# Memory attention: probabilities divided before they are turned, weighted sums computed already turned

### What does this kernel compute?

```python
def _memory_cross_attention(xn, mem, mem_g, w_mq, w_mkv, w_mo):
    b, s, _ = xn.shape                                   # s = 512, 64 rows on each core
    m = mem.shape[1]                                     # 256
    q = (xn @ w_mq).reshape(b, s, H_MEM, MEM_HD)         # 4 heads of 128
    kv = (_rmsnorm(mem, mem_g) @ w_mkv).reshape(b, m, H_MEM, 2 * MEM_HD)
    k, v = kv[..., :MEM_HD], kv[..., MEM_HD:]
    sc = jnp.einsum('bqhd,bmhd->bhqm', q, k).astype(jnp.float32) * (MEM_HD ** -0.5)
    p = jax.nn.softmax(sc, axis=-1).astype(v.dtype)
    o = jnp.einsum('bhqm,bmhd->bqhd', p, v).reshape(b, s, MEM_WIDTH)
    return o @ w_mo

h = h + _hybrid_mixer(...)                               # two attentions of 8 heads each
h = h + _memory_cross_attention(_rmsnorm(h, g_q), mem, g_kv, w_mq, w_mkv, w_mo)
h = h + _swiglu(_rmsnorm(h, g_ffn), w_gate, w_up, w_down)  # 1024 -> 2816 -> 1024
return _rmsnorm(h, final_norm_g)
```

### What does the change do?

VectorE multiplies the exponentials by the reciprocals of their sums right after the scores' step, and the transposes MPT wait for that. MPV makes the values the stationary side (128 columns) and the turned probabilities the moving side (64 columns), with the two halves of the values as the outer loop, so its result is already turned; ScalarE copies it to `mo_t`. The step moT and the tile `mo_nat` are gone, and one constant step of 3 products after MPV replaces those of 3, 2 and 2.

```diff
-STEPS += [("constant", 1, 3), ("MPV",), ("constant", 2, 2), ("moT",), ("constant", 3, 2)]
+STEPS += [("MPV",), ("constant", 1, 3)]
...
-                elif kind == "moT":
+                elif kind == "MPV":
                     src = full(step)
                     act.activation(mo_t[:, :, :], src[:, 0:256].rearrange("p (h n) -> p h n", h=2),
                                    ACT.Copy).then_inc(read(step, "ACT"), 1)
...
                     dve.tensor_reduce(neg_max[:, 2 * PAIRS:2 * PAIRS + 2], ...)
-                elif kind == "MPV":
                     c = slice(2 * PAIRS, 2 * PAIRS + 2)
-                    dve.wait_ge(*taken(("MS",), "ACT"))
+                    dve.wait_ge(*taken(step, "ACT"))
                     link(dve.reciprocal(row_inv[:, c], row_sum[:, c]))
-                    src = full(step)
-                    dve.tensor_tensor(mo_nat[:, :].rearrange("p (h n) -> p h n", h=2),
-                                      src[:, 0:256].rearrange("p (h n) -> p h n", h=2),
-                                      row_inv[:, c].unsqueeze(2).to_broadcast([P, 2, MEM_HD]),
-                                      ALU.mult).then_inc(read(step, "DVE"), 1)
+                    shares = probs[:, 0, :].rearrange("p (u n) -> p u n", u=2)
+                    dve.tensor_tensor(shares, shares, row_inv[:, c].unsqueeze(2).to_broadcast([P, 2, MEM]),
+                                      ALU.mult).then_inc(mem_shares, 1)
...
-                        pe.wait_ge(*taken(("moT",), "ACT"))
+                        pe.wait_ge(*taken(("MPV",), "ACT"))
...
                 elif kind == "MPT":
                     dst = claim(step)
-                    pe.wait_ge(*taken(("MS",), "ACT"))
+                    pe.wait_ge(mem_shares, 1)
...
                 elif kind == "MPV":
                     dst = claim(step)
                     pe.wait_ge(*taken(("MPT",), "ACT"))
                     for m in range(NM):
                         pe.wait_ge(*taken(("mv", m), "DVE" if m else "ACT"))
-                    for h in range(2):
-                        for m in range(NM):
+                        for h in range(2):
                             for s in range(SIDES):
                                 ss = slice(s * OWN, (s + 1) * OWN)
                                 head = 2 * s + h
-                                mm = pe.matmul(dst[ss, h * P:(h + 1) * P], probs_t[:, 0, 2 * h + m, ss],
-                                               mv[:, m, head * P:(head + 1) * P], start=m == 0, stop=m == NM - 1,
+                                mm = pe.matmul(dst[:, h * P + s * OWN:h * P + (s + 1) * OWN], mv[:, m, head * P:(head + 1) * P],
+                                               probs_t[:, 0, 2 * h + m, ss], start=m + h + s == 0, stop=m == NM - 1,
                                                skip_group_check=True)
                     mm.then_inc(full(step), 1)
-                elif kind == "moT":
-                    dst = claim(step)
-                    pe.wait_ge(*taken(("MPV",), "DVE"))
-                    transposes(dst, [mo_nat[:, h * P:(h + 1) * P] for h in range(2)]).then_inc(full(step), 1)
```

More of the change, by code:

```diff
@@ L123 @@
            "qrT": ("ACT",), "cum": ("ACT", "DVE"), "mixT": ("DVE",), "ssq": ("DVE",), "hT": ("DVE",), "h sum": ("DVE",),
-           "mqT": ("ACT",), "MS": ("ACT", "DVE"), "MPT": ("ACT",), "MPV": ("DVE",), "moT": ("ACT",), "ffT": ("ACT",)}
+           "mqT": ("ACT",), "MS": ("ACT", "DVE"), "MPT": ("ACT",), "MPV": ("ACT",), "ffT": ("ACT",)}
 ADDED = tuple(HALVED)
@@ L424, in build @@
         mq_t = sb("mq_t", [P, 2, P], F32, z + kb)
-        mo_nat = sb("mo_nat", [P, 256], F32, z + 2 * kb)
         mo_t = sb("mo_t", [P, 2, P], F32, z + 3 * kb)
@@ L472, in build @@
         x_hi, x_lo, x_squared, x_summed, own_made = (sem(n) for n in ("x_hi", "x_lo", "x_squared", "x_summed", "own_made"))
-        mem_hi, mem_lo, mem_squared, mem_summed = (sem(n) for n in ("mem_hi", "mem_lo", "mem_squared", "mem_summed"))
+        mem_hi, mem_lo, mem_squared, mem_summed, mem_shares = (sem(n) for n in (
+            "mem_hi", "mem_lo", "mem_squared", "mem_summed", "mem_shares"))
         masks_made, mask_made = sem("masks_made"), sem("mask_made")
```

### What does the profiler show before the change?

The page is one execution under the profiler, slowest core; times in us unless marked ns, Lnnn a source line. Parts: engine busy times, 40 slices in busy tenths (PEclk is TensorE's granted clock), DMA queues, the critical chain, the costliest instruction groups (busy, mean ns, idle before and its releaser), DMA issues.

```text
span 235.7 us, 4454 instructions; the slowest of 8 cores (231.3 to 235.7 us)
## 1 busy us (share of the span) xinstructions
PE 219.5 (93%) x1425; PEld 144.8 (61%) x1425; DVE 87.6 (37%) x171; ACT 76.4 (32%) x159; POOL 23.0 (10%) x57
## 2 busy tenths in 40 slices
PE   7759999986999999999999999998999999999990
PEld 2459988763658568877539977684533333456660
DVE  0159665648156286735634544412200101010101
ACT  2269484252155349422336413221103020100000
POOL 2040002764101000001000110000000000000000
PEclk9976999997999999999999999999999999999997
DMA  6999997276889858996679899999999999999901
GB/s 157 254 328 305 238 290 249 95 196 250 290 219 313 298 138 275 270 336 225 225 222 299 291 300 308 332 337 343 319 322 308 325 329 317 347 334 330 321 40 45
DMA packets 18869, 63.16 MB, mean 268 GB/s; under 512 B 2352, under 2 KB 2352, under 8 KB 18848
## 3 DMA queue, kind: packets, MB, share of 16 engines
q1 hardware_dynamic: 17792, 60.73, 80.9%
q0 software_dynamic: 400, 0.96, 1.9%
q10 hardware_dynamic: 656, 1.20, 1.7%
HBM read 62.62 MB, written 0.26 MB: 267 GB/s over the span
## 4 chain that ended last, share of the span: by engine, by line
PE 80%; DMA 5%; POOL 5%; issue 3%; DVE 3%; ACT 1%; ACTq 1%; POOLq 1%; DVEq 0%
PE bank L1208 34%; PE bank L1200 12%; PE bank L1202 11%; PE bank L1201 11%; DMA x_raw<-in_xt 5%; PE bank L1215 4%; PE bank L1400 2%; PE bank L1441 1%; POOL stat L598 1%; PE bank L1377 1%; PE bank L1413 1%; PE bank L1417 1%; DVE km L985 1%; PE bank L1461 1%; DVE w_halves L915 1%
## 5 line engine op out<-in xcount | busy, mean ns | idle before, releaser
L915 DVE SCALAR_TENSOR_TENSOR w_halves<-w_raw,gains,w_halves 128x512 fp32r<-128x512 f32 (+2 forms) x46 | 28.1, 620 | 23.2 <-ACT w_halves L703 22.9
L703 ACT ACTIVATE w_halves<-w_raw,gains 128x512 fp32r<-128x512 f32 (+2 forms) x46 | 27.7, 612 | 17.8 <-PE bank L1202 16.0
L1200 PE MATMUL bank<-w_halves,xt 128*128 128x296 f32 (+1 forms) x64 | 23.7, 371 | 4.2 <-DVE w_halves L915 4.2
L598 POOL TENSOR_TENSOR stat<-stat,neg_half 128x1 f32<-128x1 f32 (+3 forms) x9 | 6.8, 753 | 174.4 <-DVE stat L1168 93.6
L1202 PE MATMUL bank<-w_halves,xt 128*128 128x296 f32 (+1 forms) x64 | 23.2, 363 | 0.0
L1201 PE MATMUL bank<-w_halves,xt 128*128 128x296 f32 (+1 forms) x64 | 23.1, 362 | 0.0
L1208 PE MATMUL bank<-w_raw,h_t 128*64 128x512 f32 (+2 forms) x88 | 18.3, 529 | 0.0
L1200 PEld LDWEIGHTS bank<-w_halves,xt 128*128 128x128 f32 x64 | 13.1, 205 | 8.0 <-issue 6.8
L1046 DVE SCALAR_TENSOR_TENSOR hidden<-bank,stat,silu 128x512 f32<-128x512 f32 (+1 forms) x3 | 2.1, 706 | 32.8 <-PE bank L1208 32.8
L1202 PEld LDWEIGHTS bank<-w_halves,xt 128*128 128x128 f32 x64 | 13.1, 205 | 1.3
L1201 PEld LDWEIGHTS bank<-w_halves,xt 128*128 128x128 f32 x64 | 13.1, 204 | 1.1
(11 more groups left out here) (256 smaller groups left out, 385.9 us busy)
## 6 DMA issues: line engine op xcount, KB each, us to landing
w_raw<-in_w SPq DMA_DIRECT2D x47, 512.0 KB, 7.9
late_x<-in_w SPq DMA_DIRECT2D x22, 512.0 KB, 8.8
w_raw<-in_w SPq DMA_DIRECT2D x13, 384.0 KB, 14.0
late_halves<-in_w SPq DMA_DIRECT2D x7, 512.0 KB, 13.3
late_mem<-in_w SPq DMA_DIRECT2D x6, 512.0 KB, 15.6
late_vm<-in_w SPq DMA_DIRECT2D x4, 512.0 KB, 11.5
w_raw<-in_w SPq DMA_DIRECT2D x4, 296.0 KB, 8.2
x_raw<-in_xt SPq DMA_DIRECT2D x2, 512.0 KB, 10.1
```

Of the source, the lines that this page charges most:

```text
L598: return pool.tensor_tensor(dst, src, neg_half[:, 0:src.shape[1]], ALU.pow)
L703: act.activation(halves(n)[0], raw(n), ACT.Copy, scale=gains[:, g:g + 1]).then_inc(w_hi, 1)
L915: dve.scalar_tensor_tensor(lo, raw(n), gains[:, g:g + 1], hi.bitcast(F32), ALU.mult, ALU.subtract).then_inc(w_lo, 1)
L1200: pe.matmul(dst, lhs[0], rhs[0], start=first, stop=False, skip_group_check=True)
```

### How fast was the old version?

| | |
|---|---|
| Time, median of 3 runs | 235.89 us (235.81 to 236.8) |
| The profiled execution's own time | 237.48 us |
| Span of the profiled core, the slowest of 8 | 235.7 us (the others from 231.3) |
| TensorE busy | 219.5 us (93%), 1425 instructions |
| TensorE weight loads | 144.8 us (61%) |
| VectorE, ScalarE, GpSimd busy | 87.6 us (37%), 76.4 us (32%), 23.0 us (10%) |
| Mean transfer rate | 268 GB/s, 63.16 MB |
| Granted TensorE clock, mean of the span (this core) | 0.973 |
| Chain that ended last, by engine | PE 80%, DMA 5%, POOL 5%, issue 3%, DVE 3%, ACT 1% |
| Zero products (line 1286) | 23 products, 8.6 us busy |

### What happened to the run time?

New time over old: 0.996, so close to no change.

The changed kernel takes 234.98 us (median of 22 runs, 233.28 to 236.24) where the kernel before takes 235.87 us (22 runs, 234.95 to 236.84). The ratio is 0.996, with a 95% interval of 0.9943 to 0.9978: faster by about 0.9 us, or 0.4%.

What follows compares the result with a forecast made beforehand. TensorE was taken to bound the kernel to its end. Sums ending near 162.9 to 163.1 us, zero products (0.65) and issue gap (0.25) start the projection at about 163.9, 1.1 us earlier: 234.9 us, range 234.2 to 235.7.

Steps and rivals of the forecast that it cites:

- The full-width loads: In the weighted sums: 16 weight loads of 128 columns in place of 64, estimated at 0.11 to 0.13 us each.
- The strongest case for slower: In the weighted sums: loads don't overlap products, sixteen pairs take 4 us, kernel ends near 236.9 us; slower by over 0.5%: 0.07.
- The division ahead: Before the probabilities' transposes: reciprocal and multiplication on VectorE, about 1.1 us, done by 156.4 us, hidden before 157.3 us.
- the three zero products and an issue gap: Between weighted sums and projection: about 0.65 us covering ScalarE's 0.39 us copy, then 0.25 us; projection starts at about 163.9 us.
- 1.1 was forecast: At the output projection's start: about 163.9 us in place of 164.99 us, 1.1 us earlier.
- The gain reached the end in full: From 161 us to the end: a gain should arrive in full, transfers nearly done by 224 us, some 4 us ahead.
- TensorE's only long waits: From the memory's last projection to the end: the only long waits are those the change touches; no size given.

### Why was the prediction right?

**The main cause.** The changed kernel is 0.9 us faster (234.98 against 235.87 us, ratio 0.996, 0.9943 to 0.9978) since the output projection starts 0.98 us sooner behind the eviction of the values. The stretch from the start of ScalarE's eviction of their first half to the projection's first product is 3.64 us where it was 4.62 us, within 0.01 us on all eight cores. The way from the end of the weighted sums to the projection fell from 1.92 to 0.83 us, as the division on VectorE and the two transposes no longer stand in it, and the sums themselves end 0.09 us later. Neither part of the change does this alone. With the turned result but both halves of the values awaited first, the stretch was 4.41 to 4.57 us; with the probabilities still the stationary side and only the first half's products started early, it was 4.19 us. That the time came out at 234.98 us where 234.9 was forecast is in part luck: the measured gain of 0.9 us has an interval of 0.5 to 1.3 us.

**The full-width loads cost what was forecast, and nearly all of it is hidden.** The prediction took 0.11 to 0.13 us for each of the sixteen weight loads of 128 columns, from four transposes in a row. They came every (1.86 - 0.19) / 15 = 0.11 us; the loads of 64 columns came every (0.88 - 0.14) / 15 = 0.05 us. The block of products grew from 1.10 to 1.97 us. With both halves awaited first all of it lay on the path: the sums ended 3.57 us into the stretch, where the kernel before ends them at 2.71 and the changed kernel at 2.80. In the changed kernel the products start 0.63 us before VectorE's eviction ends, time for about six of the sixteen at 0.11 us each, and the rest follow without a pause. The Trainium skill (TensorE: Matmul & The Clock Gate, LDWEIGHTS (loading the stationary operand)) says that a weight load lasts about its columns divided by 1.2, in ns, whatever its rows. By that rule I estimate 107 ns for 128 columns and 53 ns for 64. The distances in this trace agree, 0.11 and 0.05 us; the single records, 0.19 and 0.14 us, are longer than that, and consecutive ones overlap.

**The strongest case for slower did not occur.** It had the full loads not overlap the short products, at 0.25 us or more for each pair. The products came every 0.11 us, one whole load of 0.19 us and one product of 0.28 us overlapping with their neighbours.

**The division ahead is hidden.** The forecast was 1.1 us from the end of the exponentials, ending about 0.9 us before the transposes of the probabilities; it took 1.06 us, of them 0.96 from the reciprocal's start, and ended 0.93 us before them. With only the division moved the stretch stayed at 4.62 us.

**Where the start of the projection was read wrong, and the number held by luck.** The prediction let the three zero products and an issue gap set it, with ScalarE's copy underneath: 0.65 + 0.25 = 0.90 us behind the sums. But without any zero product the stretch is the same 3.64 us, so they do not set it. The copy does: it starts 0.09 us behind the sums, takes 0.38 us, and the projection starts 0.36 us behind its end, 0.83 us in all. The two sums happen to lie 0.07 us apart. The gain is 0.98 us where 1.1 was forecast chiefly because the sums started later: the first product began 0.14 us behind ScalarE's eviction where the prediction let it begin at once.

**Taking zero products away is not the gain.** The change took four of seven. In the kernel before, without those four, the stretch was 4.71 us on seven of eight cores in place of 4.62, and on three cores the granted clock fell to 0.50 for some 3 us, and they took 1.4 us longer on the way to the end.

**The gain reached the end in full, with less room than was thought.** The prediction took it from the transfers, which were nearly done 4 us ahead of the last products on one core. In the changed kernel no core waited for a transfer behind the projection, and the rest of the way took 70.82 us against 70.71. It also held that TensorE's only long waits on this way are those that the change touches; there is one more, of 0.98 us for ScalarE's squares ahead of the last normalization, the same in both kernels. But in three other kernels some cores did wait for their last weights: three of eight with the changed kernel's last three zero products left out, one of them idle for 1.3 us and 2.0 us longer on the way to the end; two with the kernel before and only the order of the halves changed; and one with only the division moved, where the projection starts no sooner than before. Two of the first three were the last of their execution to reach the projection, so a late core has no sure room either. What delays the last transfers was not found. A gain of several us at this place should not be counted in full.

### What carries over to other kernels?

When a result must be turned before its next use, see whether swapping the stationary and the moving side gives it turned at once; anything that scales its rows, such as a softmax's division, must then move ahead, to where an idle engine can hide it. The swap is paid for in wider weight loads, so look for a wait under which part of the products can start, and order them by whichever operand arrives first: here that order decided whether 0.05 to 0.2 us or 1 us was gained. Measure such a change by the stretch between two steps that both kernels share, on every core, for the spans of two profiles can differ by twice the gain for reasons of their own.

### What did the runs show of the hardware that was not expected?

- In the kernel before without four zero products of 0.22 us each, TensorE idled 0.41, 0.68 and 0.92 us in the stretch. The granted clock went from 1.00 to 0.50 during the last of these waits on three of eight cores and stayed at 1.00 on five, with the same instructions. In the profiles of the other six kernels it stayed at 1.00 there on all 48 cores, also in the changed kernel without any zero products, idle for 0.30 and 0.84 us. One profile of each does not tell how often either happens, nor that the zero products alone prevent it.
- In the changed kernel zero products in a wait did not make the following step later: with the copy as the last condition, the projection started 0.36 us behind it with three zero products in between and 0.36 us behind it with none, and in the kernel before 0.36 us behind it with two and 0.45 us with none on seven of eight cores.
- With the same order of instructions the stretch took one of two values 0.15 us apart (4.41 and 4.56 us) on the cores of one profile, and likewise 4.62 and 4.71 us in another. What decides it was not found.
